# Retention layers: head outputs of heads 0 to 2 and keys of heads 1 to 3 turned by transposing DMAs instead of TensorE

## What was changed

For heads 0 to 2 `ret_zt` leaves TensorE: SyncE issues one transposing DMA a segment, from SG (128 x 1024, bf16, 256 KB) straight into V, and ScalarE scales V in place. For heads 1 to 3 and segments 0 to 3 `ret_kt` leaves TensorE too: two transposing DMAs a segment (128 x 256, 64 KB each) fill one half of KS, and ScalarE makes both scaled halves from it. The output of head 3, all keys of head 0, and the keys of segment 4 stay as they were. For each head that is 5 + 8 transposing DMAs, at three head changes in each of two layers.

```diff
@@ tensor program, ret_layer
                         ret_vg(l, h, 1, 2 * s + 1)
-                        if s == 0 and h > 0:
-                            ret_zt(l, h - 1, 4)
...
-                        if r >= 1:
+                        if r >= 1 and h == H - 1:
                             ret_zt(l, h, r - 1)
...
-                        if h + 1 < H:
-                            for k in NEXTK[r]:
-                                ret_kt(l, h + 1, k)
@@ scalar program
             def ret_gate(l, h, t):
                 q.wait_ge(pe_done, ("vg", l, h, 1, t))
                 if h > 0:
-                    q.wait_ge(pe_done, ("zt", l, h - 1, t // 2))
+                    q.wait_ge(zt_in[t // 2], (l, h - 1))
...
+            def ret_ks_in_place(l, h, r):
+                q.wait_ge(kt_in[r], (l, h))
+                q.wait_ge(dve_done, ("colsS", l, h))
+                e.activation(out=KS[:, 2 * r, 1, :], in_=KS[:, 2 * r, 0, :], func=AF.Identity, scale=COLS[:, h, 2:3])
+                e.activation(out=KS[:, 2 * r, 0, :], in_=KS[:, 2 * r, 0, :], func=AF.Identity, scale=COLS[:, h, 1:2])
+                e.activation(out=KS[:, 2 * r + 1, 1, :], in_=KS[:, 2 * r + 1, 0, :], func=AF.Identity, scale=COLS[:, h, 3:4])
+                e.activation(out=KS[:, 2 * r + 1, 0, :], in_=KS[:, 2 * r + 1, 0, :], func=AF.Identity, scale=COLS[:, h, 0:1]).then_inc(*act_done.mark(("ks", l, h, r)))
...
+            def ret_z_in_place(l, h, r, j):
+                q.wait_ge(zt_in[r], (l, h))
+                for c in range(4):
+                    zv = V[h % 2][:, 2 * r:2 * r + 2, c * 128:(c + 1) * 128]
+                    last = e.activation(out=zv, in_=zv, func=AF.Identity, scale=prm("gng", j * 16 + h * 4 + c, 1))
+                last.then_inc(*act_done.mark(("z", l, h, r)))
@@ scalar program, ret_layer
-                        if s == 0 and h > 0:
-                            ret_z(l, h - 1, 4, j)
...
                             ret_state(l, h, 1, 2 - s)
+                            if s == 0 and h > 0:
+                                ret_z_in_place(l, h - 1, 4, j)
...
                         if r >= 1:
-                            ret_z(l, h, r - 1, j)
+                            (ret_z_in_place if h + 1 < H else ret_z)(l, h, r - 1, j)
...
                             for k in NEXTK[r]:
-                                ret_ks(l, h + 1, k)
+                                ret_ks_in_place(l, h + 1, k)
@@ sync program
+            def turned_keys(l, h, r):
+                q.wait_ge(dve_done, ("r1", l, h, 1, r // 2))
+                q.wait_ge(pe_done, ("kv", l, h - 1, 1, 4, 1))
+                sem, n = kt_in[r].mark((l, h))
+                for x in range(2):
+                    e.dma_start_transpose(out=KS[:, 2 * r:2 * r + 2, 0, x * 128:(x + 1) * 128], in_=R1[:, 2 + x, r * SEG:(r + 1) * SEG]).then_inc(sem, n // 2)
+
+            def turned_out(l, h, r):
+                q.wait_ge(act_done, ("sgo", l, h, 2 * r + 1))
+                e.dma_start_transpose(out=V[h % 2][:, 2 * r:2 * r + 2, :].rearrange("p t (c m) -> p (t c) m", m=128),
+                                      in_=SG[:, 2 * r:2 * r + 2, :].rearrange("p t v -> p (t v)")).then_inc(*zt_in[r].mark((l, h)))
@@ sync program, ret_layer, for each head h, ahead of its state stores
+                    if h > 0:
+                        turned_out(l, h - 1, 0)
+                        turned_keys(l, h, 0)
+                        turned_out(l, h - 1, 1)
+                        for r in (3, 1, 2):
+                            turned_keys(l, h, r)
+                        for r in range(2, NSEG):
+                            turned_out(l, h - 1, r)
                     for s in range(NSEG):
                         state(l, j, h, 0, s)
                         state(l, j, h, 1, SEGB[s])
```

More of the change, by code:

```diff
@@ L105 @@
     transpose = activation = tensor_tensor = tensor_scalar = scalar_tensor_tensor = matmul
-    tensor_copy = reciprocal = memset = bn_stats = bn_aggr = dma_start = matmul
+    tensor_copy = reciprocal = memset = bn_stats = bn_aggr = dma_start = dma_start_transpose = matmul
 def _param_layout():
@@ L361, in build_program @@
         y2_out = [Count(nc, f"y2_out{k}", 16) for k in range(4)]
+        zt_in = [Count(nc, f"zt_in{k}", 16) for k in range(5)]
+        kt_in = [Count(nc, f"kt_in{k}", 32) for k in range(4)]
         counts = [pe_done, act_done, dve_done, pool_done, prm_in, cond_in, *wo_in, wo3_in, *wx_in, *wg_in, *cwo_in, rope_in, taps_in, *u8_in, *c_in,
-                  *x_in, *ada0_in, *wa_in, *wb_in, *ada_in, *ext_in, *st_out[0], *st_out[1], *y_out, *y2_out]
+                  *x_in, *ada0_in, *wa_in, *wb_in, *ada_in, *ext_in, *st_out[0], *st_out[1], *y_out, *y2_out, *zt_in, *kt_in]
         banks = Banks()
```

## The program it belongs to

```python
def retention_mixer(h, w_in, log_decay, gn_g, w_out, s_init, rope):
    q, k, v, g = jnp.split(h @ w_in, [D_MODEL, 2 * D_MODEL, 2 * D_MODEL + D_INNER], axis=-1)
    ...                                   # by head; rope on q and k
    o_f, s_f = retention_scan(q, k, v, log_gamma[0], s_init[:, 0])
    o_b, s_b = retention_scan(q[:, ::-1], k[:, ::-1], v[:, ::-1], log_gamma[1], s_init[:, 1])
    o = head_norm(o_f + o_b[:, ::-1], gn_g).reshape(B, L, D_INNER)
    return (o * jax.nn.silu(g)) @ w_out, jnp.stack([s_f, s_b], axis=1)

# in retention_scan, by chunks of 128 tokens:
    scores = einsum('bnihk,bnjhk->bnhij', qc, kc) * decay_in
    o_in = einsum('bnhij,bnjhv->bnihv', scores, vc)
    kv = einsum('bnjhk,jh,bnjhv->bnhkv', kc, w_k, vc)      # w_k: decay to the chunk's end
    s_fin, s_prev = lax.scan(lambda s, kv_n: (g_chunk * s + kv_n, s), s0, kv)
    o_x = einsum('bnihk,ih,bnhkv->bnihv', qc, w_q, s_prev)
```

## Baseline

| | |
|---|---|
| median of 3 runs | 1598.19 us (1597.47 to 1684.83) |
| profiled execution | 1592.55 us, span of its slowest core 1591.0 us |
| spans of the 8 cores | 1584.4 to 1591.0 us, granted TensorE clock 0.987 to 0.997 |
| TensorE busy | 1488.0 us, 94% of the span |
| VectorE / ScalarE busy | 955.5 us (60%) / 853.1 us (54%) |
| chain of waits that ended last | TensorE 80%, VectorE 7%, DMA 4%, ScalarE 4% |
| DMA | 182.68 MB, mean 115 GB/s; SyncE's queue takes 18.3% of 16 engines' span, GpSimd's 39.6% |

### One profiled run, no edit

The page is one execution under the profiler, slowest core; times in us unless marked ns, Lnnn a source line. Parts: engine busy times, 40 slices in busy tenths (PEclk is TensorE's granted clock), DMA queues, the critical chain, the costliest instruction groups (busy, mean ns, idle before and its releaser), DMA issues.

```text
span 1591.0 us, 29433 instructions; the slowest of 8 cores (1584.4 to 1591.0 us)
## 1 busy us (share of the span) xinstructions
PE 1488.0 (94%) x9624; PEld 823.4 (52%) x9624; DVE 955.5 (60%) x1848; ACT 853.1 (54%) x1773; POOL 171.3 (11%) x287
## 2 busy tenths in 40 slices
PE   1699999999999999998989999999999999999995
PEld 0266666455554545544446666644554454554542
DVE  1354445974746675765775434488564656666677
ACT  2723336765665637356383333576575574545735
POOL 4012212100000000001111212030000000000000
PEclk9799999999999999999999999999999999999998
DMA  9768895915055562636945798593414646175243
GB/s 212 129 126 146 151 175 92 167 24 107 14 133 120 114 153 30 158 79 136 159 71 107 126 175 150 113 155 58 73 47 80 172 80 157 31 158 107 80 93 133
DMA packets 131523, 182.68 MB, mean 115 GB/s; under 512 B 11952, under 2 KB 59056, under 8 KB 131120
## 3 DMA queue, kind: packets, MB, share of 16 engines
q0 software_dynamic: 59968, 94.91, 39.6%
q1 hardware_dynamic: 70832, 85.36, 18.3%
q10 hardware_dynamic: 576, 0.52, 0.1%
HBM read 206.18 MB, written 47.19 MB: 159 GB/s over the span
## 4 chain that ended last, share of the span: by engine, by line
PE 80%; DVE 7%; DMA 4%; ACT 4%; issue 4%; DVEq 0%; SPq 0%; ACTq 0%; POOLq 0%
PE ps L478 15%; PE ps L595 13%; PE ps L574 8%; PE ps L586 7%; PE ps L671 6%; PE ps L494 5%; PE ps L563 4%; PE ps L646 3%; DMA XT<-xT 3%; PE ps L479 2%; PE ps L632 2%; PE ps L596 2%; PE ps L631 2%; PE ps L672 2%; DMA st<-FST 1%
## 5 line engine op out<-in xcount | busy, mean ns | idle before, releaser
L595 PE MATMUL ps<-WB,HT 128*128 128x512 bf16 x1120 | 267.8, 379 | 12.2 <-DVE AR L1323 7.1
L478 PE MATMUL ps<-HT,WA 128*128 128x512 bf16 (+1 forms) x1176 | 239.6, 345 | 10.7 <-ACT HT L784 8.9
L1201 DVE SCALAR_TENSOR_TENSOR XT<-ps,MOD,XT 128x512 f32<-128x512 f32 (+1 forms) x240 | 150.4, 657 | 82.7 <-PE ps L576 43.8
L595 PEld LDWEIGHTS ps<-WB,HT 128*128 128x128 bf16 x1120 | 108.2, 98 | 143.9 <-issue 17.3
L1153 DVE TENSOR_TENSOR WB<-ps,FST 128x512 bf16<-128x512 f32 (+1 forms) x96 | 57.6, 602 | 190.4 <-ACT FST L800 188.2
L478 PEld LDWEIGHTS ps<-HT,WA 128*128 128x128 bf16 x1176 | 113.1, 98 | 108.6 <-issue 14.7
L800 ACT ACTIVATE FST<-ps 128x512 f32<-128x512 f32 (+1 forms) x96 | 50.4, 526 | 212.1 <-PE ps L479 202.2
L574 PE MATMUL ps<-AR 128*128 128x512 bf16 (+1 forms) x720 | 137.7, 343 | 2.6 <-ACT TB L901 2.6
L586 PE MATMUL ps<-HT,WA 128*128 128x512 bf16 (+1 forms) x672 | 135.5, 343 | 1.7 <-DVE AR L1323 1.7
L574 PEld LDWEIGHTS ps<-AR 128*128 128x128 bf16 x720 | 69.9, 98 | 62.6 <-issue 4.9
L671 PE MATMUL ps<-AR,ADA 128*128 128x512 bf16 (+1 forms) x432 | 100.1, 343 | 1.7 <-DMA ADA<-rwout 1.7
(11 more groups left out here) (239 smaller groups left out, 2766.9 us busy)
## 6 DMA issues: line engine op xcount, KB each, us to landing
st<-FST SPq DMA_DIRECT2D x160, 256.0 KB, 3.1
WA<-cwin POOLq DMA_DIRECT2D x68, 256.0 KB, 7.0
WB<-rwvg POOLq DMA_DIRECT2D x16, 1024.0 KB, 13.2
AR<-WB SPq DMA_DIRECT2D x128, 90.0 KB, 9.0
ADA<-adaw POOLq DMA_DIRECT2D x32, 256.0 KB, 7.6
FST<-adaw POOLq DMA_DIRECT2D x32, 256.0 KB, 7.7
AR<-cwout POOLq DMA_DIRECT2D x16, 512.0 KB, 30.9
WA<-rwqk POOLq DMA_DIRECT2D x32, 256.0 KB, 5.7
```

The costliest lines, as they stand in the source:

```text
L478: e.matmul(pa[:, :n], lhsT=w[:, kt, :], rhs=HT[:, kt, t0:t0 + n], start=(kt == 0), stop=False)
L595: e.matmul(pv[:], lhsT=HT[:, kt, t * 128:(t + 1) * 128], rhs=wv[:, kt, :], start=(kt == 0), stop=False)
L1201: e.scalar_tensor_tensor(out=XT[:, ft, t0:t0 + n], in0=pbank(key)[:, :n], scalar=MODS[l][:, 16 + ft, cond_of(bi):cond_of(bi) + 1], in1=XT[ ...
```

## On the chip

The kernel now needs 1.1% more time.

The changed kernel takes 1614.47 us (median of 4 runs, 1614.01 to 1617.14) where the kernel before takes 1597.83 us beside it: a ratio of 1.0113, 95% interval 1.0093 to 1.0133. This ratio, like the two further down, is taken from the means of the fast runs alone: of the kernel before, one run of 1684.83 us, in a slower state of the chip, is left out of it. The changed kernel is 16.6 us slower, where 17 us less had been forecast. The profiled run's slowest core has a span of 1612.6 us.

A forecast was written before the change was run, and what follows sets the result against it. TensorE was taken as the limit where the change acts: 1598.2 us less 18.9 us of transposes gives 1579.3 us, plus 2 us of small waits about 1581 us, with 8 chances in 10 for 1573 to 1606 us.

The forecast's parts named there:

- TensorE is the limit, and the transposes on it are worth 18.9 us: At six head changes, 30 output segments at 0.45 us and 24 key segments at 0.225 us leave TensorE: 18.9 us less.
- A transposing DMA of 256 KB is about as quick as a plain store (3.1 us): On SyncE, 13 transposing DMAs a head change, each as quick as a plain store, would take 40 us of a 95 us head.
- The last output segment ... is the tightest. I take 2 us in all for small waits there: At head changes, the next head's output projection needs this segment's scaled copy; small waits there add 2 us in all.
- The DMA share of 0.11: In a head's second part, where most transposing DMAs fall, the DMA engines are busy for only 0.11 of the time.
- The forecast's way to a slower kernel: At head changes, 13 DMAs of 9.3 us overrun 95 us, ScalarE and TensorE wait: about 1750 us; slower by over 2%: 0.18.

## Afterwards

### Why the prediction was wrong

It forecast 1581 us, 17 us less than before, and 1614.47 us were measured, 16.6 us more.

- **TensorE is the limit, and the transposes on it are worth 18.9 us: right.** The forecast took 0.45 us for a segment's output and 0.225 us for its keys. A kernel with 24 of the 30 output segments and all keys turned by DMAs (only the fifth output segment of each head on TensorE) took 1578.22 us, a ratio of 0.9902 (0.9885 to 0.9919) to the kernel before: 15.8 us saved, where the same durations give 18.9 - 6 x 0.45 = 16.2 us. That the two come so close is in part chance: on core 0 this kernel gained about 19 us over the head changes and lost 4.4 us again in the last head of layer 1, where its granted clock was 0.50 for 3.4 and 6.8 us and that of the kernel before stayed at 1.00.
- **A transposing DMA of 256 KB is about as quick as a plain store (3.1 us): right for most of them, where the DMA engines have room.** The median landing of the 30 was 3.3 us on core 4; nine took 5.4 to 8.2 us without a wait of the output projection behind them, four took 12.9 to 14.9 us.
- **"The last output segment ... is the tightest. I take 2 us in all for small waits there": this is the step that failed.** The place was right and the size was not, and no row stood behind the 2 us: the output projection that needs this segment waits 26.5 us there (core 4; 23.6 us on core 0), and TensorE ran its next matmuls at half clock each time, which cost another 8.3 us in that line. The DMA share of 0.11 that the forecast used is that of the second part of a head. The fifth segment's DMA is issued at the very end of that part, in the same microseconds in which the end of the projections releases 2 MB of weight loads for the next head; the stretch behind has a share of 1.0. It landed after 14.9 us, and the output projection stood waiting for the segment from 9.5 us after issue on.
- **The forecast's way to a slower kernel, every transposing DMA at a third of the speed, is not what happened.** That way also gave all 13 DMAs of a head change 9.3 us, though eight of them move 64 KB, and set them beside 90 KB transfers of 9.0 us, which is a third of the rate; the 64 KB ones landed after 2.4 us (median). Two of the three head changes of each layer have one late landing that the output projection waits for. At the third, TensorE waits 2.7 us (layer 1) and 2.3 us (layer 3) for a gate activation that stands behind the scaling of the fifth segment in ScalarE's order.

The main cause of the measured outcome is thus the fifth output segment's transposing DMA, which shares the DMA engines with the weight loads: putting this one segment back on TensorE turned +16.6 us into -15.8 us, each against the kernel before measured beside it. That the loads delay it is shown by holding them until it had landed: it then landed after 3.0 to 3.1 us at the four head changes of core 0, and TensorE's wait there fell from 23.6 to 10.0 us. That small pieces are a part of the delay is shown by copies, without turning, of the same 256 KB in its place: at these four head changes of core 0 they landed after 7.7 to 9.7 us in rows of 2 KB and after 11.9 to 14.0 us in pieces of 256 bytes, the latter with a wait on TensorE of 26.4 us, much as with the transposing DMA (11.7 to 14.8 us and 23.6 us on this core). Where no weight loads ran, both copies landed after 2.3 us. So the company accounts for 5 to 7 us whatever the pieces, and the small pieces for the rest, which is the part that TensorE waits for.

A second, smaller cause was hidden behind the first. The change puts ScalarE's scaling of this segment behind four state copies, two of which wait for VectorE; with the landing early, 2.5 us of wait at each of four head changes stayed until the scaling was moved ahead. The same order is behind the waits of 2.7 and 2.3 us for a gate activation at the third head changes; with the scaling moved ahead they were 1.2 and 1.1 us (core 0).

Holding the loads isn't a cure: with it and the scaling ahead the kernel took 1594.84 us, a ratio of 0.9999 (0.9989 to 1.0009), and VectorE's wait for the state stores, on which the loads then fell, rose to 24.8 us from 5.7 us in the kernel with the segment on TensorE (core 0 of both). That core falls behind by 17.2 us at the four head changes, of 19.3 us between the two profiled spans; the rest wasn't followed, and that the loads delay the stores is read from the waits, not tested.

The Trainium skill, "DMA: Bandwidth & Descriptors", section "Queues, rings and completion order", says that a DMA engine takes turns between its queues packet by packet, and finishes a packet of one before it goes to the next. The trace agrees in the direction: small pieces finish together with the big load (14.9 and 14.6 us). By turns alone, though, the copy in rows of 2 KB (8 rows for each of 16 engines, against 68 packets each of the loads, 1088 in the stretch shown) should have been nearly as quick as without company (2.3 us), and beside the loads it took 7.7 to 9.7 us. The Trainium skill, "Advanced Engine Details and Errata", section "X-Bar Transpose (TRN2)", calls transposing DMAs as fast as regular ones. The trace nearly agrees where the DMA engines have room (3.0 to 3.5 us for 256 KB, against 2.3 us for the plain copy); beside the loads it doesn't, with 11.7 to 14.8 us against 7.7 to 9.7 us for the plain copy in rows of 2 KB.

### What to carry to other kernels

Work moved from a busy engine to a DMA is worth what the engine did for it, for every piece whose result isn't wanted before its landing in the worst company, not in the median. Look at the DMA share of the microseconds in which each piece will be issued and what releases other transfers at the same moment; a mean over the stage (0.11 here) hides the one instant that matters (1.0). Where one piece out of many is tight, leave that one where it was; moving the competing loads may only move the collision.

### What the runs showed of the hardware

- A 256 KB transposing DMA within SBUF landed 3.0 to 3.5 us after issue in 17 of 30 cases of one core, with the engines mostly free, one of 64 KB after 2.4 us (median of 48), and the 256 KB one after 14.9 us beside 2 MB of weight loads, together with the last of them.
- A plain copy of 256 KB within SBUF landed after 2.3 us where no weight loads ran, whether in rows of 2 KB or in pieces of 256 bytes. Beside 2 MB of loads the same copies took 7.7 to 9.7 us and 11.9 to 14.0 us.
- After each of TensorE's four waits of 5.3 to 7.3 us the granted clock was 0.50, the 1.2 GHz level, for the next 3 to 6 us of its work, and three matmuls of 512 columns took 1.48 us in place of 0.81 us. After the four waits of 2.5 us, with the loads held, it was 0.50 behind two of them, where such a matmul took 634 ns, and stayed at 1.00 behind the other two, where it took 379 ns.
